# RG-LRU gates as 64 by 64 blocks with the backward halves exchanged, and gate activations that wait for the scans

## The chip, the cores and the metric

The kernel runs on one core of a Trainium2 chip. The metric is the device time of one execution in microseconds (us), taken on the slowest core, which is here the only one.

## The reference

Two sequences of 256 tokens with 1024 features each, `x_prompt` and `x_sample`, go through the same trunk of two layers. A layer is a half SwiGLU block, a mixer and another half SwiGLU block, each added to the scaled input and followed by a layer norm. The mixer of the first (even) layer is an mLSTM beside an RG-LRU, that of the second (odd) layer an HGRN2 beside a retention. The change lies in the RG-LRU, cut here to what matters:

```python
def rglru_direction(x, w_a, b_a, w_x, b_x, lam):      # 16 blocks of 64 by 64
    xb = x.reshape(B, L, LRU_BLOCKS, LRU_BDIM)
    r = sigmoid(einsum('blnc,ncd->blnd', xb, w_a).reshape(B, L, W) + b_a)
    i = sigmoid(einsum('blnc,ncd->blnd', xb, w_x).reshape(B, L, W) + b_x)
    log_a = -LRU_C * r * softplus(-lam)
    a = exp(log_a)
    b = sqrt(-expm1(2.0 * log_a)) * i * x
    _, h = associative_scan(_linear_combine, (a, b), axis=1)   # h_t = a_t * h_(t-1) + b_t
    return h

def rglru_mixer(u, g, ...):
    x = dw_conv(u, conv_w, conv_b)                    # 4 taps
    h_f = rglru_direction(x, w_a[0], ...)
    h_b = flip(rglru_direction(flip(x, 1), w_a[1], ...), 1)
    return (h_f + h_b) * gelu(g)
```

## The kernel before

Features lie on the 128 partitions, and the 512 tokens of both sequences lie on the free axis, so a feature vector of 1024 is eight tiles of 128 by 512. Six stages follow each other: ffn, even mixer, ffn, ffn, odd mixer, ffn. Weights come from memory in slots of 128 by 1024, loaded by SP into two buffers `raw`. ACT copies a slot to a rounded type (`split`, L1196, into `wh`), POOL subtracts that from the original (`lo`, L449, into `wl`), and PE multiplies with both halves, three matmuls of 128 by 512 per block of 128 by 128 (`proj`, L545 to L547; in the stage of the change mostly `proj_late`, L527, L528 and, for the rest `wl`, L533). A slot can be split only when PE has used up the one before it in the same buffer.

The even stage (`even` of each engine) first runs a loop over eight tiles t of 128 channels. In it PE does three projections per tile: `ev_m` (mLSTM input, bank 0), `ev_u` (RG-LRU input, bank 1) and `ev_g` (RG-LRU gate, bank 2). After the second one PE does `inner(t - 1)`, small matmuls of the mLSTM (L800 queries, L811 gate rows, L823 values), and then `lru_gates(t)`, L787 to L794. These are four fp32 matmuls with a 128 by 128 weight that holds two 64 by 64 blocks on its diagonal and zeros elsewhere, one for each of two gates g (recurrence and input) and two directions d (forward and backward), into the banks 5, 3, 4 and 7. SP loads the blocks into `lbd` (L414 to L419) when the semaphore `lg_mm` has counted the four gates of the tile before.

ACT's order in a tile t (written out by hand, L1409 to L1434): copy of `ev_m`'s result (`inner_in`, L1387), `split`, copy of `ev_u`'s result (`lru_in`, L1365), `split`, query and value copies, then `gates(t)` (four tanh, L1373; a sigmoid is worked out as (tanh + 1) / 2), `decay(t)` (two exp into `la`, two tanh, L1345 to L1356), the third `split`, `decay_root` (one square root over both directions, L1337), `silu` and `gelu` (L1343). `gates(t)` starts only when `mix_done` has counted t, the finished outputs of tile t - 1, because it writes `th`, the one tile that holds the gates, the roots and the scans' results.

DVE's order in a tile t (L1928 to L1943): the mLSTM convolution of four taps (`conv`, L1859 to L1869), then ix = (ix + 1) * x in one instruction for both directions (L1937), the RG-LRU convolution of tile t + 1 (`lru_conv`, the same `conv`, three of its instructions at L1863), at t = 2 and 4 the centring of two value tiles (`value_centre`, L1911 to L1913), `scaled_input` (L1882 and L1883, which need ACT's root), four scans of 256 steps (L1888, L1889), `recurrent_out` (L1893 to L1899: sum of both directions L1894, product with gelu L1896, rounded cast into `yhB` L1897, subtraction into `ylB` L1898, which counts `mix_done`), and the block weights of the mLSTM for tile t + 1 (`weights`, L1915 to L1923). For the last tile `recurrent_out` stands later. `step` makes DVE wait for its own instruction before the next one.

After the loop the gate rows of the mLSTM are finished: ACT and DVE work through a short chain (L1953 to L1967) whose last result is `gi`, and PE's 16 passes of L883, which spread `gi` over the partitions, wait for it by the semaphore `g_done`. PE's attention work of the mLSTM follows (among it L893, whose result DVE reads in L2003).

The names are: `th` with root = `th[:, 0]` and ix = `th[:, 1]`, each of two directions of 512; `la` the decays; `lx` the RG-LRU convolution's result and `lum` its input; `hbias` and `sp` per-channel constants of the gates; `gelu_of(t)` the gelu tile; `lt_done` the count of the gate tanh. The trace names the tiles `sb_th`, `sb_la` and so on.

Of the kernel before, what the change touches and what calls it, by code (L numbers as in the profile page):

```python
# [13 lines left out]
F32 = mybir.dt.float32  # L14
F32R = mybir.dt.float32r
U8 = mybir.dt.uint8
ALU = mybir.AluOpType
ACT = mybir.ActivationFunctionType

P = 128  # L20
SEQS, L = 2, 256
T = SEQS * L
# [3 lines left out]
KD = D // P  # L26
# [38 lines left out]
def build(nc, a):  # L65
# [67 lines left out]
    yhB = sb("yhB", [P, KD, T], F32R, ma)  # L133
    ylB = sb("ylB", [P, KD, T], F32R, ma)
# [20 lines left out]
    lx = sb("lx", [P, SEQS, L], F32, e1)  # L155
    lum = sb("lum", [P, SEQS, L + PAD + 1], F32, e1)
    lbd = sb("lbd", [P, 4, P], F32, e1)
# [71 lines left out]
    with ExitStack() as ctx:  # L229
        ps = ctx.enter_context(nc.psum_tensor("ps", [P, 8, T], F32))  # L230

        def sem(name):
            return ctx.enter_context(nc.semaphore("s_" + name))
# [30 lines left out]
            sem(n) for n in ("rows_a", "g_done", "marg_done", "thr_done", "gT_mm", "gT_ev"))  # L264
        mb_mm, part_in, qk_mm, t_done, e_done, s_done = (
            sem(n) for n in ("mb_mm", "part_in", "qk_mm", "t_done", "e_done", "s_done"))
        den_mm, abs_done, dmax_done, att_done, z_done = (
            sem(n) for n in ("den_mm", "abs_done", "dmax_done", "att_done", "z_done"))

# [57 lines left out]
        def gelu_of(t):  # L327

            return lgl if t < KD - 1 else lg7
# [188 lines left out]
        def _(pe):  # L518
# [264 lines left out]
            def even(n0, st, rest):  # L783
# [3 lines left out]
                def lru_gates(t):  # L787
                    pe.wait_ge(lx_done, t + 1)
                    pe.wait_ge(bd_in, 32 * (t + 1))
                    for g, bank in enumerate(LRU_BANKS):  # L790
                        if t >= 1:
                            pe.wait_ge(lt_done, 4 * t - 3 + g)
                        pe.matmul(ps[:, bank, :], lbd[:, g, :], lx[:].rearrange("p s t -> p (s t)"),
                                  start=True, stop=True).then_inc(lg_mm, 1)  # L794

                def inner(t):

# [393 lines left out]
        def _(act):  # L1191
# [131 lines left out]
            def even(n0):  # L1323
# [41 lines left out]
                    act.activation(lum[:, :, 2:2 + L], seqs(ps[:, 1, :]), ACT.Copy).then_inc(lu_ev, 1)  # L1365

                def gates(t):
                    if t >= 1:
                        act.wait_ge(mix_done, t)
                    for g in range(2):  # L1370
                        for d in range(2):
                            act.wait_ge(lg_mm, 4 * t + 2 * g + d + 1)
                            act.activation(th[:, g, d, :], ps[:, LRU_BANKS[2 * g + d], :], ACT.Tanh, scale=0.5,  # L1373
                                           bias=hbias[:, (2 * g + d) * KD + t:(2 * g + d) * KD + t + 1]).then_inc(lt_done, 1)
# [252 lines left out]
        def _(dve):  # L1627
            steps = [0]

            def step(ins, n=None):  # L1630


                steps[0] += 1
                ins.then_inc(step_done, 1)
                dve.wait_ge(step_done, steps[0] + loop[0])
# [236 lines left out]
            def even(n0):  # L1872
# [12 lines left out]
                def scans(t):  # L1885
                    for q in range(SEQS):
                        c = slice(q * L, (q + 1) * L)
                        dve.tensor_tensor_scan(ix[:, 0, c], la[:, 0, c], root[:, 0, c], 0.0, ALU.mult, ALU.add)  # L1888
                        ins = dve.tensor_tensor_scan(ix[:, 1, c][:, ::-1], la[:, 1, c][:, ::-1],  # L1889
                                                     root[:, 1, c][:, ::-1], 0.0, ALU.mult, ALU.add)  # L1890
                    step(ins)

                def recurrent_out(t):  # L1893
                    step(dve.tensor_tensor(ix[:, 0, :], ix[:, 0, :], ix[:, 1, :], ALU.add))  # L1894
                    dve.wait_ge(gelu_done, t + 1)
                    step(dve.tensor_tensor(ix[:, 0, :], ix[:, 0, :], gelu_of(t)[:], ALU.mult))  # L1896
                    step(dve.tensor_copy(yhB[:, t, :], ix[:, 0, :]))  # L1897
                    dve.tensor_tensor(ylB[:, t, :], ix[:, 0, :], yhB[:, t, :].bitcast(F32),  # L1898
                                      ALU.subtract).then_inc(mix_done, 1)  # L1899

                def lru_conv(t):
# [27 lines left out]
                for t in range(KD):  # L1929
                    if t >= 1:  # L1930
                        dve.wait_ge(c_done, t)
                    dve.wait_ge(u_ev, t + 1)
                    conv(um[:, t % 2, :, :], cv, "ml_cw", None, t).then_inc(c_lin, 1)
                    dve.wait_ge(lt_done, 4 * t + 4)
                    dve.wait_ge(lx_done, t + 1)
                    x_ = lx[:].rearrange("p s t -> p (s t)")[:, None, :].to_broadcast([P, 2, T])
                    dve.scalar_tensor_tensor(ix, ix, 1.0, x_, ALU.add, ALU.mult).then_inc(lix_done, 1)  # L1937
                    dve.wait_ge(lix_done, t + 1)
                    if t < KD - 1:
                        lru_conv(t + 1)  # L1940
                    if t in (2, 4):
                        value_centre(t // 2 - 1)
                    if t < KD - 1:  # L1943
                        scaled_input(t)
                        scans(t)
                        recurrent_out(t)
                        if t >= 1:
                            weights(t + 1)
# [317 lines left out]
def _layout(v):  # L2266

    def cols(w):
        return np.asarray(w).reshape(-1, P).T

    def slots(w, kh, tiles):

        k, m = w.shape
        w = w.reshape(kh, k // P // kh, P, m // P, P).transpose(3, 0, 2, 1, 4)[tiles]
        return w.reshape(len(tiles) * kh, P, -1)

    v = {k: np.asarray(w) for k, w in v.items()}
    x_in = np.concatenate([v["x_prompt"][0], v["x_sample"][0]], 0).T.reshape(KD, P, T)
    ffn = [(v["ffn_a_w_in"][0], v["ffn_a_w_out"][0]), (v["ffn_b_w_in"][0], v["ffn_b_w_out"][0]),
           (v["ffn_a_w_in"][1], v["ffn_a_w_out"][1]), (v["ffn_b_w_in"][1], v["ffn_b_w_out"][1])]  # L2280
    pairs = [t for j in range(FT) for t in (j, FT + j)]
    def u(t):
        return [2 * KD + t] if t < KD else []

    ev = slots(v["ev_w_in"][0], 1, u(0) + [0, 3 * KD] + u(1) + [i for t in range(1, KD) for i in [t] + u(t + 1) + [
        3 * KD + t]] + list(range(KD, 2 * KD)))
    evo = slots(v["ev_w_out"][0], 2, list(range(KD)))
    z, f = ev[3 * KD:], evo[1::2]
    ev = np.concatenate([ev[:3 * KD], z[0:2], f[0:5], z[2:4], f[5:6], z[4:6], f[6:7], z[6:8], f[7:8]])
    def inner(h):  # L2290
        return [part * KD + h for part in range(5)]

    def turn(part, r):
        return [(5 + part) * KD + HT * r + z for z in range(HT)]

    od = inner(0)
    for h in range(HG):
        n = inner(h + 1) if h < HG - 1 else turn(0, 0) + turn(1, 0)
        od += [n[0], 7 * KD + h, n[1], 8 * KD + h] + n[2:]
    od = slots(v["od_w_in"][0], 1, od + [t for r in range(1, NH) for t in turn(0, r) + turn(1, r)])  # L2300
    odo = slots(v["od_w_out"][0], 2, list(range(KD)))
    f, at = odo[0::2], 5 + 7 * HG - 1
    od = np.concatenate([od[:at]] + [w for r in range(NH) for w in (od[at + 4 * r:at + 4 * r + 4], f[2 * r:2 * r + 2])])
    every = list(range(KD))
    con, pmask, sel, gsel, odc = _host_constants()
    vec = np.concatenate([cols(v[n]) for n in (
        "ln_g", "ln_b", "ml_conv_w", "ml_conv_b", "ml_norm_g", "lru_conv_w", "lru_conv_b", "lru_b_a", "lru_b_x",
        "lru_lambda", "hg_lb_logits", "hg_norm_g", "ret_norm_g")], 1)
    w4 = np.stack([v[n].reshape(KD, P, 4) for n in ("ml_wq", "ml_wk", "ml_wv")]).transpose(2, 0, 1, 3)
    wg = np.stack([v["ml_w_ig"][0, 0], v["ml_w_fg"][0, 0], v["ml_w_ig"][0, 1], v["ml_w_fg"][0, 1]], 1)  # L2310
    wg = wg.reshape(3, KD, 32, 1, 4, 4 * NH).repeat(4, 3).reshape(3, KD, P, 4, 4 * NH).transpose(2, 0, 1, 4, 3)
    wkr = v["ml_wk"].reshape(KD, 32, 1, 16).repeat(4, 2).reshape(KD, P, 4, 4).transpose(1, 0, 2, 3)
    gb = np.zeros((P, 2), np.float32)
    for row in range(4):
        for g, name in enumerate(("ml_b_ig", "ml_b_fg")):
            gb[CW * row:CW * row + NH, g] = v[name][0, row // 2]
    lru = np.stack([v["lru_w_a"][0, 0], v["lru_w_a"][0, 1], v["lru_w_x"][0, 0], v["lru_w_x"][0, 1]], 2)
    out = {
        "x_in": x_in, "con": con, "vec": vec, "pmask": pmask, "sel": sel, "odc": odc, "w4": w4,
        "wgs": wg, "wkr": wkr, "gb": gb, "gsel": gsel, "w_lru": lru,  # L2320
        "w_in": np.concatenate([slots(w, 1, pairs) for w, _ in ffn]),
        "w_out": np.concatenate([slots(w, 2, every) for _, w in ffn]),
        "w_ev": ev, "w_evo": evo[0::2],
        "w_od": od, "w_odo": odo[1::2],
    }
    return {k: np.ascontiguousarray(w) for k, w in out.items()}
# [15 lines left out]
```

## Time and profile before

| what | value |
|---|---|
| three runs | 2490.56, 2490.62, 2491.01 us; median 2490.62 |
| profiled execution | 2490.46 us, of which the span from first to last instruction is 2488.6 |
| mean granted clock of TensorE | 0.997 |
| PE busy | 2439.9 us (98% of the span) |
| DVE busy | 1318.2 us (53%) |
| ACT busy | 890.9 us (36%) |
| POOL busy | 1052.1 us (42%) |
| read from HBM | 216.35 MB, 88 GB/s written and read over the span |

Busy shares are averages over all six stages, and a matmul counts as busy from its issue, also while it runs behind others. Times inside the trace count from the first instruction of the span. An instruction's row gives its start, its duration, engine, line, operation, output and inputs, and the shape; "x4" means that four of them follow in one group, and a bracket at the end is the idle time of the engine before it with the instruction that ended it.

### The profile page before, as it was taken

How to read it: one execution, taken by the hardware profiler on the slowest of the kernel's cores; microseconds unless marked ns; L12 is line 12 of the kernel's file. 1: busy time of each engine (PE TensorE's matmuls, PEld its weight loads, DVE VectorE, ACT ScalarE, POOL GpSimd, SP SyncE). 2: the span in 40 equal slices, each digit the busy share in tenths (PEclk: the TensorE clock that was granted, in tenths of full speed). 3: DMA queues.
4: the chain of work that ended last, by engine and by line, in shares of the span. 5: the costliest groups of instructions: out<-in, count | busy, mean ns of one | idle time of the engine just before them, and what ended most of it. 6: DMA issues, size and time to landing. Idle time of an engine off the chain costs nothing.

```text
span 2488.6 us, 35226 instructions
## 1 busy us (share of the span) xinstructions
PE 2439.9 (98%) x13108; PEld 1998.2 (80%) x13108; DVE 1318.2 (53%) x1530; ACT 890.9 (36%) x1162; POOL 1052.1 (42%) x490
## 2 busy tenths in 40 slices
PE   8999999998999999999999999999999999999998
PEld 7888887676777888888888888777777887888887
DVE  3333448887876333245333246678887557433335
ACT  3222226784434222214222215445554333322212
POOL 6444444332235444445444445333332334444443
PEclk9999999999999999999999999999999999999999
DMA  5323222221112232332222332222222222223322
GB/s 167 100 93 103 98 87 75 75 72 60 57 63 84 94 95 98 102 101 77 93 97 97 105 107 78 85 77 73 82 77 69 73 80 85 85 95 98 105 93 81
DMA packets 63892, 219.89 MB, mean 88 GB/s; under 512 B 10951, under 2 KB 15047, under 8 KB 63664
## 3 DMA queue, kind: packets, MB, share of 16 engines
q1 hardware_dynamic: 63120, 216.03, 26.5%
q0 software_dynamic: 672, 2.44, 0.3%
q8 instruction: 73, 1.20, 0.2%
q14 instruction: 27, 0.22, 0.0%
HBM read 216.35 MB, written 2.10 MB: 88 GB/s over the span
## 4 chain that ended last, share of the span: by engine, by line
PE 83%; DVE 10%; ACT 3%; issue 2%; POOL 1%; DMA 0%; ACTq 0%; DVEq 0%; POOLq 0%
PE ps L545 24%; PE ps L547 24%; PE ps L546 24%; DVE sb_x L1788 1%; PE ps L1023 1%; POOL sb_wl L449 1%; DVE sb_th L1889 1%; DVE sb_x L1780 1%; DVE sb_Up L2067 1%; PE ps L527 1%; PE ps L883 1%; PE ps L528 1%; PE ps L533 1%; PE ps L731 1%; PE ps L727 1%
## 5 line engine op out<-in xcount | busy, mean ns | idle before, releaser
L449 POOL TENSOR_TENSOR sb_wl<-sb_raw,sb_wh 128x1024 fp32r<-128x1024 f32 (+1 forms) x376 | 975.0, 2594 | 1380.9 <-ACT sb_wh L1196 1368.4
L1196 ACT ACTIVATE sb_wh<-sb_raw 128x1024 fp32r<-128x1024 f32 (+1 forms) x376 | 419.1, 1115 | 1306.6 <-PE ps L547 1242.8
L545 PE MATMUL ps<-sb_xh,sb_wh 128*128 128x512 f32 x1936 | 765.4, 395 | 0.8 <-DVE sb_rq L2153 0.5
L547 PE MATMUL ps<-sb_xl,sb_wh 128*128 128x512 f32 x1936 | 754.1, 390 | 0.0
L546 PE MATMUL ps<-sb_xh,sb_wl 128*128 128x512 f32 x1936 | 753.8, 389 | 0.0
L545 PEld LDWEIGHTS ps<-sb_xh,sb_wh 128*128 128x128 f32 x1936 | 363.4, 188 | 79.8 <-issue 3.1
L547 PEld LDWEIGHTS ps<-sb_xl,sb_wh 128*128 128x128 f32 x1936 | 363.4, 188 | 76.1
L546 PEld LDWEIGHTS ps<-sb_xh,sb_wl 128*128 128x128 f32 x1936 | 363.6, 188 | 74.9 <-issue 1.7
L1692 DVE SCALAR_TENSOR_TENSOR sb_hf<-sb_sg,ps 128x512 f32<-128x512 f32 x88 | 60.5, 687 | 585.6 <-PE ps L547 564.3
L545 PE MATMUL ps<-sb_hh,sb_wh 128*128 128x512 f32 x616 | 239.7, 389 | 0.8 <-POOL sb_wl L449 0.8
L547 PE MATMUL ps<-sb_hl,sb_wh 128*128 128x512 f32 x616 | 239.7, 389 | 0.0
L546 PE MATMUL ps<-sb_hh,sb_wl 128*128 128x512 f32 x616 | 239.6, 389 | 0.0
L1697 DVE TENSOR_TENSOR sb_hl<-sb_hf,sb_hh 128x512 f32 x88 | 227.5, 2586 | 10.8
L545 PEld LDWEIGHTS ps<-sb_hh,sb_wh 128*128 128x128 f32 x616 | 115.6, 188 | 25.3 <-issue 1.2
L546 PEld LDWEIGHTS ps<-sb_hh,sb_wl 128*128 128x128 f32 x616 | 115.6, 188 | 24.1
L547 PEld LDWEIGHTS ps<-sb_hl,sb_wh 128*128 128x128 f32 x616 | 115.6, 188 | 23.9
L1733 DVE TENSOR_TENSOR sb_x<-sb_x,ps 128x512 f32 (+1 forms) x30 | 20.6, 688 | 165.8 <-PE ps L547 164.6
L527 PE MATMUL ps<-sb_xh,sb_wh 128*128 128x512 f32 x208 | 84.4, 406 | 1.3 <-ACT sb_wh L1196 1.3
L528 PE MATMUL ps<-sb_xl,sb_wh 128*128 128x512 f32 x208 | 81.2, 390 | 0.0
L1741 DVE TENSOR_TENSOR sb_lt<-sb_lt 128x512 f32<-128x512 f32 x30 | 78.9, 2630 | 1.0
L576 PE MATMUL ps<-sb_xh,sb_wh 128*128 128x256 f32 x192 | 52.4, 316 | 16.5 <-POOL sb_wl L449 8.4
L1542 ACT ACTIVATE sb_KQ<-sb_Lo 128x512 f32<-128x512 f32 x56 | 36.1, 644 | 90.0 <-DVE sb_Up L2116 73.8
(343 smaller groups left out, 3004.8 us busy)
## 6 DMA issues: line engine op xcount, KB each, us to landing
sb_raw<-w_in SPq DMA_DIRECT2D x176, 512.0 KB, 3.6
sb_raw<-w_out SPq DMA_DIRECT2D x64, 704.0 KB, 4.0
sb_raw<-w_od SPq DMA_DIRECT2D x80, 512.0 KB, 3.6
sb_raw<-w_ev SPq DMA_DIRECT2D x40, 512.0 KB, 3.7
sb_raw<-w_evo SPq DMA_DIRECT2D x8, 512.0 KB, 3.6
sb_raw<-w_odo SPq DMA_DIRECT2D x8, 512.0 KB, 3.5
sb_x<-x_in SPq DMA_DIRECT2D x8, 256.0 KB, 6.6
out<-sb_x SPq DMA_DIRECT2D x16, 128.0 KB, 1.8
```

The lines of the kernel that those rows point to most:

```text
L449: pool.tensor_tensor(wl[:, sl.par, 0:n], raw[:, sl.par, 0:n], wh[:, sl.par, 0:n].bitcast(F32), ALU.subtract).then_inc(lo_done, 1)
L527: pe.matmul(out, w_h, rh(k), start=k == 0, stop=False)
L528: pe.matmul(out, w_h, rl(k), start=False, stop=False)
L545: pe.matmul(out, w_h, rh(k), start=start and k == 0, stop=False)
L546: pe.matmul(out, w_l, rh(k), start=False, stop=False)
L547: mm = pe.matmul(out, w_h, rl(k), start=False, stop=stop and k == kt - 1)
L576: return pe.matmul(out[z][:, part(q)], w[:, sls[z].par, k * P:(k + 1) * P], x_[:, k, part(q)], start=start, stop=stop)
L1196: act.activation(wh[:, sl.par, 0:kt * P], raw[:, sl.par, 0:kt * P], ACT.Copy).then_inc(hi_done, 1)
L1542: act.activation(halves(KQ_l, 1 << l)[0], halves(Lo[:], 1 << l)[0], ACT.Copy)
L1692: dve.scalar_tensor_tensor(hf[:, b, :], sg[:, b, :], 0.5, ps[:, 2 * b + 1, :], ALU.mult, ALU.mult).then_inc(glu_done, 1)
L1697: dve.tensor_tensor(hl[:, bass.ds(j, 1), :].rearrange("p a t -> p (a t)"), hf[:, b, :], hh_j.bitcast(F32), ALU.subtract).then_inc(h_done, 1)
L1741: dve.tensor_tensor(Q, Q, sq, ALU.add).then_inc(sq_done, 1)
```

## The change

Three things are changed in the eight tiles of the even stage.

On PE the four gate matmuls of a tile become eight: for each gate and direction one for each block of 64 channels, which uses a 64 by 64 quarter of the array. The forward ones (d = 0) read the partitions of a half and write the same half. The backward ones (d = 1) write the other half, so that the backward gates of the upper 64 channels stand on the lower partitions and the other way round. The waits for `lt_done` are made per gate pair, not per gate.

On DVE what belongs to the backward direction meets the forward layout in two places. ix of the backward direction reads `lx` from the other half, in two instructions of 64 partitions, with one of 128 by 512 for the forward direction. The sum of both directions becomes two additions of 64 partitions, each with one input from the other half. The product with gelu is written into the gelu tile in place of `ix`, and cast and subtraction read it there.

The waits: the first two gate tanh of a tile wait for the scans of the tile before (`scan_done`), the last two for the product (`sum_out`), no longer for the finished output (`mix_done`). On the host the per-channel vectors of the backward direction (two biases and lambda) are turned by halves.

```diff
@@ -264,6 +264,7 @@
+        scan_done, sum_out = sem("scan_done"), sem("sum_out")
@@ -787,11 +788,15 @@
                 def lru_gates(t):
                     pe.wait_ge(lx_done, t + 1)
                     pe.wait_ge(bd_in, 32 * (t + 1))
-                    for g, bank in enumerate(LRU_BANKS):
+                    for g in range(2):
                         if t >= 1:
-                            pe.wait_ge(lt_done, 4 * t - 3 + g)
-                        pe.matmul(ps[:, bank, :], lbd[:, g, :], lx[:].rearrange("p s t -> p (s t)"),
-                                  start=True, stop=True).then_inc(lg_mm, 1)
+                            pe.wait_ge(lt_done, 4 * t - 2 + 2 * g)
+                        for d in range(2):
+                            for b in range(2):
+                                i, o = 64 * b, 64 * (b ^ d)
+                                mm = pe.matmul(ps[o:o + 64, LRU_BANKS[2 * g + d], :], lbd[i:i + 64, 2 * g + d, i:i + 64],
+                                               lx[i:i + 64].rearrange("p s t -> p (s t)"), start=True, stop=True)
+                            mm.then_inc(lg_mm, 1)
@@ -1365,9 +1370,9 @@
                 def gates(t):
-                    if t >= 1:
-                        act.wait_ge(mix_done, t)
                     for g in range(2):
+                        if t >= 1:
+                            act.wait_ge(sum_out if g else scan_done, t)
                         for d in range(2):
                             act.wait_ge(lg_mm, 4 * t + 2 * g + d + 1)
@@ -1888,14 +1893,18 @@
-                    step(ins)
+                    ins.then_inc(scan_done, 1)
+                    dve.wait_ge(scan_done, t + 1)
 
                 def recurrent_out(t):
-                    step(dve.tensor_tensor(ix[:, 0, :], ix[:, 0, :], ix[:, 1, :], ALU.add))
+                    dve.tensor_tensor(ix[0:64, 0, :], ix[0:64, 0, :], ix[64:P, 1, :], ALU.add)
+                    step(dve.tensor_tensor(ix[64:P, 0, :], ix[64:P, 0, :], ix[0:64, 1, :], ALU.add))
                     dve.wait_ge(gelu_done, t + 1)
-                    step(dve.tensor_tensor(ix[:, 0, :], ix[:, 0, :], gelu_of(t)[:], ALU.mult))
-                    step(dve.tensor_copy(yhB[:, t, :], ix[:, 0, :]))
-                    dve.tensor_tensor(ylB[:, t, :], ix[:, 0, :], yhB[:, t, :].bitcast(F32),
+                    out = gelu_of(t)
+                    dve.tensor_tensor(out[:], ix[:, 0, :], out[:], ALU.mult).then_inc(sum_out, 1)
+                    dve.wait_ge(sum_out, t + 1)
+                    step(dve.tensor_copy(yhB[:, t, :], out[:]))
+                    dve.tensor_tensor(ylB[:, t, :], out[:], yhB[:, t, :].bitcast(F32),
                                       ALU.subtract).then_inc(mix_done, 1)
@@ -1933,8 +1942,11 @@
-                    x_ = lx[:].rearrange("p s t -> p (s t)")[:, None, :].to_broadcast([P, 2, T])
-                    dve.scalar_tensor_tensor(ix, ix, 1.0, x_, ALU.add, ALU.mult).then_inc(lix_done, 1)
+                    x_ = lx[:].rearrange("p s t -> p (s t)")
+                    dve.scalar_tensor_tensor(ix[:, 0, :], ix[:, 0, :], 1.0, x_, ALU.add, ALU.mult)
+                    dve.scalar_tensor_tensor(ix[0:64, 1, :], ix[0:64, 1, :], 1.0, x_[64:P], ALU.add, ALU.mult)
+                    dve.scalar_tensor_tensor(ix[64:P, 1, :], ix[64:P, 1, :], 1.0, x_[0:64], ALU.add,
+                                             ALU.mult).then_inc(lix_done, 1)
@@ -2303,6 +2315,14 @@
+    def backward_turned(w):
+
+        w = w.reshape(2, KD, 2, P // 2)
+        return np.stack([w[0], w[1][:, ::-1]])
+
+    for n in ("lru_b_a", "lru_b_x", "lru_lambda"):
+        v[n] = backward_turned(v[n])
```

## Rows read from the trace of the kernel before

**Rows 1.** The page's part 4: the chain that ended last, shares by engine.

```profile
PE 83%; DVE 10%; ACT 3%; issue 2%; POOL 1%; DMA 0%; ACTq 0%; DVEq 0%; POOLq 0%
```

**Rows 2.** Waits from 404 to 592 us: total us, times, longest us.

```profile
ACT sb_th L1373 <- DVE sb_ylB L1898: 29.6, 7, 6.2
DVE sb_th L1882 <- ACT sb_th L1337: 21.9, 6, 7.2
...
PE ps L883 <- DVE sb_gi L1967: 7.8, 1, 7.8
...
PE ps L800 <- ACT sb_um L1387: 1.7, 3, 0.7
PE ps L527 <- ACT sb_wh L1196: 1.3, 1, 1.3
```

**Rows 3.** The chain in order of time, 540 to 600 us: start, us, what.

```profile
540.93 2.43 ACT sb_th L1373 x4
...
556.83 2.75 DVE sb_th L1896
559.60 2.47 DVE sb_yhB L1897
...
565.28 0.76 DVE sb_cv L1863
...
584.44 5.95 PE ps L883 x16
```

**Rows 4.** PE's timeline, 533 to 541 us, and L793 from the source view.

```profile
534.81 0.41 PE L811 MATMUL ps<-sb_k_all,sb_gw 128*32 128x256 f32 x2
534.82 0.41 PE L811 MATMUL ps<-sb_um,sb_gw 128*32 128x256 f32 x2
535.05 0.39 PE L811 MATMUL ps<-sb_k_all,sb_gw 128*32 128x256 f32 x2
...
536.37 3.60 PE L793 MATMUL ps<-sb_lx,sb_lbd 128*128 128x512 f32 x8
...
L793 PE MATMUL ps<-sb_lx,sb_lbd x64: 590/592/595, 403.9 to 561.7; 128*128 128x512 f32 x64
```

**Rows 5.** DVE's and POOL's timeline in tile 6, 545 to 562 us.

```profile
545.90 2.33 DVE L1863 SCALAR_TENSOR_TENSOR sb_lx<-sb_lum,sb_vec,sb_lx 128x512 f32<-128x512 f32 x3
...
551.12 1.23 DVE L1882 SCALAR_TENSOR_TENSOR sb_th<-sb_la,sb_th 128x1024 f32<-128x1024 f32 x1 [2.89 <-ACT sb_th L1337]
...
548.78 2.40 POOL L449 TENSOR_TENSOR sb_wl<-sb_raw,sb_wh 128x1024 fp32r<-128x1024 f32 x1 [8.89 <-ACT sb_wh L1196]
556.54 5.23 POOL L449 TENSOR_TENSOR sb_wl<-sb_raw,sb_wh 128x1024 fp32r<-128x1024 f32 x2 [5.36 <-ACT sb_wh L1196]
```

**Rows 6.** ACT's timeline in tile 6: third split and square root.

```profile
547.66 1.04 ACT L1196 ACTIVATE sb_wh<-sb_raw 128x1024 fp32r<-128x1024 f32 x1
...
550.02 1.06 ACT L1337 ACTIVATE sb_th<-sb_th 128x1024 f32<-128x1024 f32 x1
```

**Rows 7.** Waits of DVE alone from 426.03 to 566.04 us.

```profile
DVE sb_th L1882 <- ACT sb_th L1337: 12.0, 4, 3.4
```

**Rows 8.** DVE's scans and ix: timeline rows, and L1937's source view.

```profile
553.63 0.69 DVE L1888 TENSOR_TENSOR_SCAN sb_th<-sb_la,sb_th 128x256 f32<-128x256 f32 x1
554.25 0.67 DVE L1889 TENSOR_TENSOR_SCAN sb_th<-sb_la,sb_th 128x256 f32<-128x256 f32 x1
...
582.48 1.38 DVE L1962 TENSOR_TENSOR_SCAN sb_g<-sb_con,sb_gf 36x256 f32<-36x256 f32 x2
...
L1937 DVE SCALAR_TENSOR_TENSOR sb_th<-sb_th,sb_lx x8: 1218/1220/1226, 410.1 to 565.9; 128x1024 f32<-128x1024 f32 x8
```

**Rows 9.** DVE's timeline at two places under a subtraction of POOL.

```profile
395.65 2.77 DVE L1863 SCALAR_TENSOR_TENSOR sb_lx<-sb_lum,sb_vec,sb_lx 128x512 f32<-128x512 f32 x1
...
459.07 1.81 DVE L1912 TENSOR_SCALAR sb_vmean<-sb_vmean 128x4 f32<-128x4 f32 x1
```

**Rows 10.** DVE's timeline at 592 us, behind the stretch of gi.

```profile
592.09 0.48 DVE L2003 SCALAR_TENSOR_TENSOR sb_Ef<-ps,sb_gT,sb_con 128x256 f32<-128x256 f32 x1 [2.53 <-PE ps L893]
```

## The prediction, made before the changed kernel was run

> **What bounds the kernel now.** I read the page first: PE has 83% of the chain that ended last [rows 1], so a cheaper matmul looks like time won. But the change touches one stage, the eight LRU tiles of the even mixer, so the next view is the waits of that stretch. There the reader should see two engines waiting for each other: ACT's gate tanh (L1373) waits 29.6 us for DVE's output (L1898), and DVE's L1882 waits 21.9 us for ACT's square root (L1337). PE waits 3.0 us for ACT in small pieces, and once for long: 7.8 us, behind the tiles, in L883 for gi [rows 2].
>
> The chain in order of time shows the loop [rows 3]. ACT's tanh for tile 6 starts at 540.93, when tile 5's output is written; ACT works through tanh, exp, tanh, split and square root until 551.08 [rows 3, 6], and DVE takes over at 551.12 with L1882 [rows 5], then scans, sum, product (L1896, 2.75 us) and cast (L1897, 2.47 us). PE stands nowhere in it until L883 at 584.44. In the same tile PE's gates run from 536.37 to 539.97 [rows 4], done before ACT comes to them at 540.93. So the stage ends when this loop of ACT and DVE ends, and PE stands still until gi comes.
>
> Why are product and cast so long? POOL's two subtractions of weights run from 556.54 to 561.77, and a DVE instruction that starts under one ends after it. The third subtraction of a tile (548.78, 2.40 us) costs nothing now: DVE's convolution had ended at 548.23 (three products, 2.33 us, from 545.90), and DVE was waiting 2.89 us for ACT [rows 5]. That free place matters below.
>
> **PE's edit.** A tile's gates are four fp32 matmuls of two passes each: 3.60 us from the first start to the last end, the last pass lasting 0.59, so seven steps of 0.43, and eight are 3.44 us [rows 4]. After: 16 quarter passes. L811 shows 32-column matmuls four abreast in one bank: four start at 534.81 and 534.82, their second passes 0.24 later [rows 4]. If quarters do the same, it is four beats of 0.43 and some 0.2 for entering and leaving: 1.9 us, 1.5 less per tile. On the path this is worth 0, because ACT, not PE, is late at the gates. Two abreast, it is 3.4 us, no change; one at a time, 6.9 us, which is a rival.
>
> **ACT's edit.** The first two tanh wait for the scans, the last two for the product, no longer for cast and subtraction. From tanh to the end of the root ACT takes 10.15 us [rows 3, 6]; without the first pair (half of 2.43) it is 8.9 us from the product on. DVE after the product has a cast (0.5), then subtraction, block weights and convolution (4.0, from 562.07 to 566.04 [rows 3]), the new ix (2.1, below) and the next convolution (0.5 and 2.33): 9.4 us, and 11.4 with the collision below. So DVE arrives at L1882 after the root and no longer waits. From the end of the first scans (426.03) to the end of the last convolution (566.04) its waits are 12.0 us, in four tiles [rows 7]. This goes: **-12.0**. Nothing is then left of DVE's idle time there, so each thing added to DVE counts in full; what is late next is DVE itself. SP's block loads wait for the gates' count, which comes no later within a tile; they and the weight loads keep their number and order, and no queue issues more.
>
> **DVE's edit.** The sum becomes two instructions of 64 partitions, and ix three of 512 elements in place of one of 1024. Fewer partitions do not make them shorter: two scans on 36 partitions take 1.38 us, one on 128 takes 0.69 [rows 8]. What does one of a row of them cost? Scans that start at the same partition follow each other after 0.62 us (553.63, 554.25). The two of L1962 are the only row with two start partitions, 0 and 64: 0.69 each, no overlap [rows 8]. The Trainium skill's page "VectorE: DVE Perf Modes", section "Two Vector instructions with no wait between them", says that an instruction whose operands start in another group of 32 partitions than the last one's is held until all earlier ones have finished; by it the sum below goes by 0.70, without it by 0.60. This trace agrees for scans; no run here shows it for an addition. I take 0.70 from the nearer row, L1962. The sum then costs 0.70 more in each of seven tiles (0 to 6): **+4.9**. ix takes 3 x 0.70 + 0.03 to the next = 2.13 instead of 1.22 + 0.03 [rows 8], 0.88 more in six tiles (1 to 6): **+5.3**. Bounds: 0.60 each, if they overlap, takes 3.0 off; if reading across halves takes as long as 1024 elements (1.25), the 32 instructions add 17. The product written into gelu's tile has the same length.
>
> **POOL's third subtraction.** It starts when the split before the root ends (548.70) and lasts as long as table load and root [rows 5, 6]. In the changed order DVE is then inside ix or the next convolution. Such an instruction does get caught: under POOL a convolution's product took 2.77 us at 395.65 [rows 9], against 0.76 free [rows 3]: 2.0 lost. In four tiles (1, 3, 5, 6) this is new: **+8.0**. In tiles 2 and 4 a tiny L1912 is already caught, 1.81 us [rows 9]; a larger one costs 0.2 more, twice: **+0.4**. Bounds: 0, if it misses, and 8.4.
>
> **Sum** at the end of the last convolution, which releases silu, exp and the rest of the way to gi: -12.0 + 4.9 + 5.3 + 8.0 + 0.4 = +6.6 us. Behind it nothing changes: from 566.04 to L883 at 584.44 [rows 3] ACT and then DVE do what they did. The last ix lies in DVE's wait of 7.2 us, the longest of L1882 [rows 2]. The last tile's longer sum comes before 592.09, where DVE waits 2.53 us for PE [rows 10]; that covers its 0.7, which would count if the cover were gone. How PE takes up work after its stall may move 1 us either way. The profiled execution took 2490.46 us, 1.86 more than its span; the median of the runs is 2490.62. 2490.46 + 6.6 = **2497.1 us**, slower by 0.27%. A measurement of this kernel can tell about 0.2% (5 us) from no change.
>
> **Rivals.**
> *The third subtraction misses* (not slower). Its place is beside a DVE that still waits for the root; then the 8.4 go, and the sum is -12.0 + 10.2 = -1.8: 2488.7 us. With the 0.60 price it is -4.8, 2485.7, and with a cheaper way round POOL's pair a little less. It decides if DVE reaches L1882 before the root ends. For it: that is so in four tiles now [rows 7]. Against it: by the count above DVE has 9.4 us of work where ACT has 8.9. 0.24.
> *Crossing halves is slow*: up to 1.25 each, 6.6 + 17 = +23.6, 2514. No row speaks for it, and none shows two inputs of one instruction in different halves. 0.08.
> *The quarters run one after another*, the packing does not happen: 16 passes of 0.43 instead of eight, 3.4 more per tile, 27 in eight tiles, less the 3.0 that PE waits for ACT there [rows 2]: +24, 2514.5. L811 speaks against it. 0.05.
>
> **How the numbers follow.** The forecast has 0.63. Its own range is 2493 to 2503: below, the 0.60 price or half the collisions; above, instructions of 0.85 (32 x 0.15 = 4.8). To leave out no more than 2 in 10, the range takes in the rival that misses and stops short of the two slow ones: 2487 to 2506. Slower by over 0.2%: four fifths of the forecast and the two slow rivals, 0.63. Within 0.2%: the rest of the forecast and most of the first rival, 0.27. Faster by over 0.2%: the first rival's better end, 0.10.
>
> **What would show it.** Right: L1882 no longer waits for L1337 in tiles 1 to 6; L1373 still waits for DVE, now for the scans; one instruction of ix or convolution of some 2.8 us per tile, under POOL; four quarter passes that start within 0.1 us; L883 still waiting 7 to 8 us for gi, but near 591. Wrong: DVE still waiting for ACT in the loop, the new instructions far from 0.70, or gates on PE longer than 3.4 us.

## The result, and the profile after

The changed kernel takes 2499.09 us (median; 2498.22 to 2499.65) against 2491.01 for the kernel before in the same comparison: ratio 1.0033, 95% interval 1.0023 to 1.0043, 8.1 us slower. The forecast was 2497.1, slower by 0.27%. The span grew from 2488.6 to 2496.4 us, at a mean granted clock of 0.995.

The waits of the changed kernel from 404 to 602 us answer to [rows 2] (line numbers have moved by 1 to 12):

```profile
ACT sb_th L1378 <- DVE sb_th L1894: 28.2, 7, 6.2
...
DVE sb_th L1887 <- ACT sb_th L1342: 8.3, 2, 6.6
PE ps L528 <- ACT sb_wh L1201: 7.7, 4, 2.7
...
PE ps L888 <- DVE sb_gi L1979: 6.4, 1, 6.4
ACT sb_th L1378 <- DVE sb_lgl L1904: 6.2, 7, 0.9
```

ACT still waits for DVE, somewhat longer than before: 28.2 us for the scans and 6.2 for the product, in place of 29.6 for the output. DVE waits for the root (L1887, before L1882) only in tiles 0 and 7. Between the first scans and the last convolution (425.95 to 573.38 us) no wait of DVE's is left, where there were 12.0 us [rows 7]. That stretch took 147.4 us against 140.0 before.

Where did the freed 12.0 us go, and 7.4 more? DVE's groups by line in the two stretches show it. First before, 426.03 to 566.04 us (busy us, mean ns of one | idle before):

```profile
L1889 DVE TENSOR_TENSOR_SCAN sb_th<-sb_la,sb_th 128x256 f32<-128x256 f32 x13 | 15.0, 1156 | 0.0
L1863 DVE SCALAR_TENSOR_TENSOR sb_lx<-sb_lum,sb_vec,sb_lx 128x512 f32<-128x512 f32 x18 | 13.5, 752 | 0.6
L1896 DVE TENSOR_TENSOR sb_th<-sb_th,sb_lgl 128x512 f32<-128x512 f32 x7 | 13.0, 1860 | 0.2
L1897 DVE CAST sb_yhB<-sb_th 128x512 fp32r<-128x512 f32 x7 | 11.1, 1590 | 0.2
L1894 DVE TENSOR_TENSOR sb_th<-sb_th 128x512 f32<-128x512 f32 x7 | 8.8, 1252 | 0.2
...
L1888 DVE TENSOR_TENSOR_SCAN sb_th<-sb_la,sb_th 128x256 f32<-128x256 f32 x12 | 8.1, 677 | 0.2
L1882 DVE SCALAR_TENSOR_TENSOR sb_th<-sb_la,sb_th 128x1024 f32<-128x1024 f32 x6 | 7.4, 1225 | 12.1 <-ACT sb_th L1337 12.0
L1883 DVE TENSOR_TENSOR sb_th<-sb_th 128x1024 f32<-128x1024 f32 x6 | 7.4, 1225 | 0.2
...
L1912 DVE TENSOR_SCALAR sb_vmean<-sb_vmean 128x4 f32<-128x4 f32 x2 | 3.6, 1810 | 0.1
```

Then the changed kernel, 425.95 to 573.38 us:

```profile
L1868 DVE SCALAR_TENSOR_TENSOR sb_lx<-sb_lum,sb_vec,sb_lx 128x512 f32<-128x512 f32 x18 | 25.6, 1425 | 0.6
L1893 DVE TENSOR_TENSOR_SCAN sb_th<-sb_la,sb_th 128x256 f32<-128x256 f32 x12 | 20.9, 1738 | 0.2
L1894 DVE TENSOR_TENSOR_SCAN sb_th<-sb_la,sb_th 128x256 f32<-128x256 f32 x13 | 19.4, 1488 | 0.0
...
L1888 DVE TENSOR_TENSOR sb_th<-sb_th 128x1024 f32<-128x1024 f32 x6 | 11.4, 1907 | 0.2
L1887 DVE SCALAR_TENSOR_TENSOR sb_th<-sb_la,sb_th 128x1024 f32<-128x1024 f32 x6 | 7.3, 1220 | 0.1
L1904 DVE TENSOR_TENSOR sb_lgl<-sb_th,sb_lgl 128x512 f32<-128x512 f32 x7 | 4.8, 693 | 0.2
...
L1900 DVE TENSOR_TENSOR sb_th<-sb_th 64x512 f32<-64x512 f32 x7 | 4.8, 687 | 0.2
L1901 DVE TENSOR_TENSOR sb_th<-sb_th 64x512 f32<-64x512 f32 x7 | 4.8, 685 | 0.1
...
L1906 DVE CAST sb_yhB<-sb_lgl 128x512 fp32r<-128x512 f32 x7 | 3.0, 427 | 0.2
...
L1921 DVE TENSOR_SCALAR sb_vmean<-sb_vmean 128x4 f32<-128x4 f32 x2 | 0.3, 170 | 0.1
```

A mean far over the free price marks instructions that stood under POOL. The convolution of `lx` rose from 13.5 to 25.6 us: 12.1 more in six tiles, 2.0 each. POOL's pair of subtractions, which used to catch product and cast (13.0 and 11.1 us), now catches the scans and, in tiles 2 and 4, L1888 (L1883 before); product and cast fell to 4.8 and 3.0.

DVE's timeline of the changed kernel in one tile, and POOL's beside it, show the same by instruction (start, us):

```profile
545.56 0.69 DVE L1904 TENSOR_TENSOR sb_lgl<-sb_th,sb_lgl 128x512 f32<-128x512 f32 x1
...
550.61 0.69 DVE L1946 SCALAR_TENSOR_TENSOR sb_th<-sb_th,sb_lx 128x512 f32<-128x512 f32 x1
551.31 0.69 DVE L1947 SCALAR_TENSOR_TENSOR sb_th<-sb_th,sb_lx 64x512 f32<-64x512 f32 x1
552.01 0.68 DVE L1948 SCALAR_TENSOR_TENSOR sb_th<-sb_th,sb_lx 64x512 f32<-64x512 f32 x1
552.73 0.55 DVE L1870 TENSOR_SCALAR sb_lx<-sb_lum,sb_vec 128x512 f32<-128x512 f32 x1
553.31 4.35 DVE L1868 SCALAR_TENSOR_TENSOR sb_lx<-sb_lum,sb_vec,sb_lx 128x512 f32<-128x512 f32 x3
557.58 1.22 DVE L1887 SCALAR_TENSOR_TENSOR sb_th<-sb_la,sb_th 128x1024 f32<-128x1024 f32 x1
...
561.28 2.78 DVE L1893 TENSOR_TENSOR_SCAN sb_th<-sb_la,sb_th 128x256 f32<-128x256 f32 x1
563.99 2.81 DVE L1894 TENSOR_TENSOR_SCAN sb_th<-sb_la,sb_th 128x256 f32<-128x256 f32 x1
566.83 0.69 DVE L1900 TENSOR_TENSOR sb_th<-sb_th 64x512 f32<-64x512 f32 x1
567.53 0.68 DVE L1901 TENSOR_TENSOR sb_th<-sb_th 64x512 f32<-64x512 f32 x1
```

```profile
552.98 2.57 POOL L450 TENSOR_TENSOR sb_wl<-sb_raw,sb_wh 128x1024 fp32r<-128x1024 f32 x1 [9.41 <-ACT sb_wh L1201]
560.73 5.52 POOL L450 TENSOR_TENSOR sb_wl<-sb_raw,sb_wh 128x1024 fp32r<-128x1024 f32 x2 [5.18 <-ACT sb_wh L1201]
```

The three products of the convolution, 2.33 us when free [rows 5], take 4.35 beside the subtraction of 552.98. DVE comes to L1887 at 557.58, and ACT's root had then been ready for 2.3 us:

```profile
554.21 1.06 ACT L1342 ACTIVATE sb_th<-sb_th 128x1024 f32<-128x1024 f32 x1
```

PE's gates became as short as the diff suggests. PE's timeline has 1.95 us where there were 3.60 [rows 4], and PE then waits for ACT's splits (L528 above, 7.7 us against 1.3):

```profile
540.14 1.95 PE L797 MATMUL ps<-sb_lx,sb_lbd 64*64 64x512 f32 x16
```

The timeline from 540.13 to 540.2 us alone shows the first four passes. A pass lasts at most 0.64 us, so the four start within some 0.02 us of each other:

```profile
540.14 0.66 PE L797 MATMUL ps<-sb_lx,sb_lbd 64*64 64x512 f32 x4
```

The chain in order of time ends the stage as before, 7.6 us later than [rows 3]:

```profile
591.48 0.49 DVE sb_gi L1979
592.01 5.81 PE ps L888 x16
```

### The profile page after: what moved, and what is told of

Read it like the earlier page. It is cut to its first block, busy times and chain, and to the rows that moved or that the text cites. A ratio compares the mean times of both kernels' runs of the same rounds, so it can differ in the third digit from the quotient of the medians.

```text
span 2496.4 us, 35385 instructions
## 1 busy us (share of the span) xinstructions
PE 2435.6 (98%) x13172; PEld 1993.0 (80%) x13172; DVE 1335.3 (53%) x1554; ACT 891.2 (36%) x1162; POOL 1055.8 (42%) x490
## 4 chain that ended last, share of the span: by engine, by line
PE 83%; DVE 11%; issue 2%; ACT 2%; POOL 1%; DMA 0%; ACTq 0%; DVEq 0%; POOLq 0%; SPq 0%
PE ps L546 24%; PE ps L548 24%; PE ps L547 24%; DVE sb_lx L1868 1%; DVE sb_th L1893 1%; PE ps L1028 1%; DVE sb_th L1894 1%; DVE sb_x L1793 1%; POOL sb_wl L450 1%; DVE sb_Up L2079 1%; PE ps L528 1%; PE ps L888 1%; DVE sb_x L1785 1%; PE ps L529 1%; PE ps L728 1%
## 5 line engine op out<-in xcount | busy, mean ns | idle before, releaser
L528 PE MATMUL ps<-sb_xh,sb_wh 128*128 128x512 f32 x208 | 84.7, 407 | 8.0 <-ACT sb_wh L1201 7.7
```

What stands on the lines that cost most here:

```text
L528: pe.matmul(out, w_h, rh(k), start=k == 0, stop=False)
```

## The experiments

Theory: the loop became DVE's, so what the change adds to DVE and what POOL holds up there counts in full, and this is more than the freed wait. Rivals: PE's quarters cost time, the earlier waits do by themselves, or crossing halves does. Each run is compared with the kernel before on the same chip (2490.9 to 2491.3 us).

**Only the moved waits.** Gates, ix and sum stay as they were; the tanh wait for scans and product.

```diff
-                    if t >= 1:
-                        act.wait_ge(mix_done, t)
                     for g in range(2):
+                        if t >= 1:
+                            act.wait_ge(sum_out if g else scan_done, t)
```

> The moved waits without the rest: four full gate matmuls, one ix, one sum as before; the gate tanh wait for the scans and for the product, which is written into gelu's tile. Theory (the loop becomes DVE's: its 12.0 us of waiting go, POOL's third subtraction now catches a convolution, +8.8, and the pair +1.0): about -2.5 us against before, between -5 and 0, with one convolution instruction of some 2.8 us in each of tiles 1 to 6. Rival (the loss of the changed kernel comes from the earlier waits, not from the extra instructions): slower than before by 5 us or more.

Measured: 2487.76 us, ratio 0.9986 [0.9977, 0.9996], 3.5 us faster. Of each engine in the window from 426 to 546 us (the columns are the length, then busy time of PE, PEld, DVE, ACT and POOL, the granted clock, DMA share and GB/s):

```profile
426.00:546.00 120.00, 120.00 (x528) 88.62 (x527) 117.17 (x129) 99.70 (x122) 42.35 (x16) 1.00 0.25 78
```

and DVE's timeline of one convolution:

```profile
543.76 4.35 DVE L1864 SCALAR_TENSOR_TENSOR sb_lx<-sb_lum,sb_vec,sb_lx 128x512 f32<-128x512 f32 x3
```

The convolution is caught here too, once in each of tiles 1 to 6. So the earlier waits are not what is slow; even with the collision they gain: from the end of the first scans to the end of the last convolution of `cv` it is 136.6 us against 140.0 before. PE has no gap left in this kernel, which had not been expected: two engines, DVE and PE, are full at once.

**Only the exchange.** The changed kernel, with the tanh waiting for `mix_done` as before.

```diff
                 def gates(t):
+                    if t >= 1:
+                        act.wait_ge(mix_done, t)
                     for g in range(2):
-                        if t >= 1:
-                            act.wait_ge(sum_out if g else scan_done, t)
```

> Quarter matmuls, two additions and three instructions of ix as in the change, but the gate tanh wait for the finished output of the tile before, as they did. Theory: the longer sum counts in seven tiles, 4.8 us; ix is hidden in the tiles where DVE still waits for the root and counts only in tiles 2 and 4, 1.7 us; DVE's wait for the root stays, and no convolution is caught by POOL's third subtraction. Together +3 to +7 us against before. Rival (only the combination with the moved waits is slow): within 1 us of before.

Measured: 2497.10 us, 1.0025 [1.0015, 1.0035], 5.8 us slower. Its waits of DVE from 426 to 566 us, and the long instructions of its timeline, have the forecast form: no convolution is caught (the 18 products of `lx` take 13.5 us, as before), and the wait for the root is 3.5 us shorter than [rows 7], the longer ix of four tiles (4 x 0.88):

```profile
DVE sb_th L1887 <- ACT sb_th L1342: 8.5, 4, 2.5
```

**Only the quarters on PE.** The new `lru_gates` in the kernel before; everything else stays.

> Only the gate matmuls as eight crossed quarter matmuls; waits and DVE's work as before. DVE does not exchange the halves, so the backward direction's gates belong to the other 64 channels of a tile. Theory (PE is not late at the gates): within 1 us of before, with gates of 1.95 us in place of 3.60 and DVE's waits unchanged. Rival (entering and leaving the quarters, or a clock that falls in PE's longer idle time, costs PE time): +3 us or more. Other rival (PE's saved 1.65 us per tile counts): -5 us or more.

Measured: 2491.42 us, 1.0002 [0.9992, 1.0011]. The gates take 1.95 us, DVE's wait for the root stays at 12.0 us. Part of PE's saved time shows as longer waits of PE for ACT from 426 to 566 us (4.4 us at the projections and 4.1 at the queries, where there were 1.3 and 1.7). The quarters neither cost nor give anything here.

**The changed kernel without the third subtraction.**

```diff
-                    los(EV_SLOTS, KD, n0, KD, begun=True)
+                    for j in range(2, 24):
+                        lo(KD, Slot(n0, 0, 2, j), 8 if j >= 8 and j % 3 == 2 else None)
...
```

> The changed kernel, with POOL's third subtraction of tiles 1 to 6 cut to 8 of 1024 columns; the rest of those six slots' low halves is left out. Theory (a convolution is caught for 2.0 us in each of six tiles, and DVE bounds the loop): 10 to 12 us faster than the changed kernel, so 2487 to 2489 us, convolutions of 0.76 throughout. Rival (DVE would wait for ACT's root or for PE instead): less than 4 us faster than the changed kernel.

Measured: 2486.46 us, 12.6 us faster than the changed kernel, a little more than forecast; 12.1 of it are the six catches (25.6 us of convolutions against 13.5). No convolution is longer than 0.76 us, and DVE's wait for the root is 0.2 us in all: DVE still bounds the loop.

**The kernel before without the third subtraction**, the same edit.

> The kernel before, with POOL's third subtraction of tiles 1 to 6 cut to 8 of 1024 columns; the rest of those six slots' low halves is left out. Theory (in this order the third subtraction lies in DVE's wait for the root in tiles 1, 3, 5 and 6, and catches only a tiny instruction in tiles 2 and 4, where the root follows 1.4 us later): 1 to 3.5 us faster than before, against 12.6 us for the same edit in the changed kernel. Rival (the subtraction costs the same in both orders, and the changed order is slow for another reason): 8 us or more faster.

Measured: 2488.95 us, 0.9991 [0.9982, 1.0001], 2.0 us faster; the interval just holds no change. The same subtraction is worth 2.0 us in the old order and 12.6 in the new one. In the old order DVE waits there anyway: without the third subtraction it waits 12.7 us for the root, with it 12.0 [rows 7].

**DVE's halves not crossed.** The changed kernel; the pairs of 64 partitions read their own half.

```diff
-                    dve.tensor_tensor(ix[0:64, 0, :], ix[0:64, 0, :], ix[64:P, 1, :], ALU.add)
+                    dve.tensor_tensor(ix[0:64, 0, :], ix[0:64, 0, :], ix[0:64, 1, :], ALU.add)
...
```

> The changed kernel, with DVE's pairs of 64 partitions reading their own half in place of the other; the exchange of halves is left out, so the backward direction's gates belong to the other 64 channels. Theory (what costs is the number of instructions, 0.70 each; crossing itself costs nothing): within 1 us of the changed kernel. Rival (the crossing costs the 0.1 us by which 0.70 is over the 0.60 of one behind the other): 1.5 to 3.5 us faster.

Measured: 2497.80 us, 1.3 us under the changed kernel, with intervals that overlap (1.0017 to 1.0036 against 1.0023 to 1.0043): between both forecasts. DVE's timeline settles what the time can't:

```profile
550.20 0.68 DVE L1946 SCALAR_TENSOR_TENSOR sb_th<-sb_th,sb_lx 128x512 f32<-128x512 f32 x1
550.80 0.68 DVE L1947 SCALAR_TENSOR_TENSOR sb_th<-sb_th,sb_lx 64x512 f32<-64x512 f32 x1
551.49 0.69 DVE L1948 SCALAR_TENSOR_TENSOR sb_th<-sb_th,sb_lx 64x512 f32<-64x512 f32 x1
```

L1947 starts 0.60 us behind L1946 when all its operands start at partition 0, and 0.70 when it reads from partition 64 (the changed kernel's rows above). L1948 starts 0.69 to 0.70 behind in both, since it starts at 64 where the one before started at 0. Crossing itself costs 0.1 us once per tile, 0.6 us in six tiles; the length of an instruction (0.68 to 0.69) is the same. The rest of the 1.3 us lies within the intervals.

**Moved waits and quarters, but ix and sum in one instruction each.** The kernel of the moved waits with the new `lru_gates`.

> The moved waits with the crossed quarter matmuls, but DVE's ix and sum as one instruction each, as before; the exchange of halves is left out, so the backward direction's gates belong to the other 64 channels. Theory (the extra instructions of the exchange cost the changed kernel 10 us, 4.8 for the sums and 5.2 for ix, and with the moved waits DVE and PE are near their bounds together): 2484 to 2489, so 10 to 15 us faster than the changed kernel and 0 to 4 faster than the moved waits alone. Rival (PE alone bounds the moved waits, so its 1.65 us per tile count in full): 2475 to 2479.

Measured: 2487.47 us, 0.9987 [0.9977, 0.9996]: 11.6 us under the changed kernel and 0.3 under the moved waits alone. The same window as above shows PE with 5.7 us to spare and DVE with as little as before:

```profile
426.00:546.00 120.00, 114.29 (x567) 83.29 (x566) 117.17 (x129) 99.37 (x122) 42.64 (x16) 1.00 0.24 77
```

So the exchange costs 11.6 us where DVE bounds the loop, and 5.8 where it waits for the root; of the 11.6, 10.0 are the added instructions (4.8 and 5.2 in the table below), and the rest was not taken apart. The quarters pay 0.3, which lies within the spread of the runs, and not the rival's 1.65 per tile. The steps add up: moved waits -3.5, quarters -0.3 and exchange +11.6 make +7.8 of the 8.1 us.

**Can the quarters be made to pay?** POOL's subtractions hold DVE for some 6 us per tile (2.0 for the convolution and 2 each for the pair's two scans, by the rows of the changed kernel), and DVE would need 3 x 1.25 to make them itself. Two runs let DVE make those of slots 6 to 25: one ahead of `scaled_input`, one behind the scans, one behind the output. POOL takes over again at slot 26. The first is made from the changed kernel:

```diff
+                def low(j):
+                    sl = Slot(n0, 0, 2, j)
+                    dve.wait_ge(lo_done, sl.n + 2)
+                    dve.wait_ge(hi_done, sl.n + 3)
+                    dve.tensor_tensor(wl[:, sl.par, 0:KD * P], raw[:, sl.par, 0:KD * P],
+                                      wh[:, sl.par, 0:KD * P].bitcast(F32), ALU.subtract).then_inc(lo_done, 1)
...
+                        if t >= 1:
+                            low(3 * t + 5)
                         scaled_input(t)
                         scans(t)
+                        low(3 * t + 6)
                         recurrent_out(t)
+                        low(3 * t + 7)
```

> The changed kernel, with the subtractions of weights in this loop (slots 6 to 25) made by DVE in place of POOL: one before the root's multiplication, one behind the scans, one behind the output. Theory (while POOL subtracts, DVE's instructions with both inputs in SBUF stand still, some 6 us per tile; made by DVE the three take 3 x 1.25): DVE's tile gets 2.4 us shorter, and the quarters keep PE's tile at some 20.5, so 12 to 18 us faster than the changed kernel, 2481 to 2487. Rival (DVE bounds the loop, so work added to it lengthens it): 20 us or more slower than the changed kernel.

Measured: 2479.41 us, 0.9952 [0.9936, 0.9969]: 19.7 us faster than the changed kernel, somewhat more than forecast, and 11.5 faster than the kernel before. DVE's timeline in one tile, and the window:

```profile
520.62 1.22 DVE L1926 TENSOR_TENSOR sb_wl<-sb_raw,sb_wh 128x1024 fp32r<-128x1024 f32 x1
...
526.04 0.67 DVE L1900 TENSOR_TENSOR_SCAN sb_th<-sb_la,sb_th 128x256 f32<-128x256 f32 x1
526.74 1.22 DVE L1926 TENSOR_TENSOR sb_wl<-sb_raw,sb_wh 128x1024 fp32r<-128x1024 f32 x1
...
538.30 2.33 DVE L1874 SCALAR_TENSOR_TENSOR sb_lx<-sb_lum,sb_vec,sb_lx 128x512 f32<-128x512 f32 x3
```

```profile
426.00:546.00 120.00, 118.93 (x591) 88.38 (x590) 116.77 (x167) 104.39 (x126) 0.00 (x0) 1.00 0.26 82
```

Scans and convolutions are back at their free lengths, and PE is nearly full again, now with shorter tiles. The second run does the same with the full gates and the moved waits.

> The moved waits alone (full gate matmuls, one ix, one sum), with the same subtractions made by DVE. Theory (with the moved waits alone PE already works without a gap from 426 to 566 us, so PE is the bound there and relief of DVE is worth nothing): 2486 to 2489, within 1.5 us of the moved waits alone. Rival (DVE still bounds it): 8 us or more faster than the moved waits alone.

Measured: 2486.32 us, 0.9981 [0.9972, 0.9991], 1.4 us under the moved waits alone, with intervals that overlap. PE has no gap from 426 to 550 us, while DVE's busy time fell to 107.97:

```profile
426.00:550.00 124.00, 124.00 (x547) 92.23 (x546) 107.97 (x148) 104.24 (x124) 0.00 (x0) 1.00 0.25 79
```

With PE as the bound, relief of DVE is worth almost nothing; in the changed kernel, where DVE is the bound, the same relief gives 19.7 us. Of these, 11.6 only make up for what the exchange costs there; against the quarters without the exchange (2487.47 us) 8.1 are left. The quarters and the exchange together are, with the relief, worth 2486.32 - 2479.41 = 6.9 us.

## Why the prediction was right

The sign, the size and the mechanism came out as forecast. The median lies 2.0 us over the forecast of 2497.1: 0.8 of it arose in the stretch of the table, 0.2 behind it, 0.5 comes from the start, since the forecast went up from 2490.46 and the kernel before had a median of 2491.01 in this comparison, and 0.4 was not located. Measured from the end of one DVE instruction to the end of the next over the stretch of [rows 7], by the groups above:

| term | forecast | measured | how |
|---|---|---|---|
| DVE's wait for the root | -12.0 | -12.4 | 12.0 of wait gone; L1887 now also starts some 0.1 us ahead of its predecessor's end |
| two additions | +4.9 | +4.8 | 1.42 us in place of 0.73, seven tiles |
| three instructions of ix | +5.3 | +5.2 | 2.12 us in place of 1.25, six tiles |
| third subtraction | +8.4 | +8.8 | `lx` convolution +12.1, L1912 -3.3 |
| POOL's pair | 0 | +1.0 | scans +17.2, L1888 +4.0; product -8.2, cast -8.1, additions' share -3.9 |
| sum | +6.6 | +7.4 | 147.4 against 140.0 |

The pair's share of the additions is what they took over 0.73 us each before (9.0 - 7 x 0.73). From the end of the last convolution to the start of L888 (18.63 us against 18.40) another 0.2 us came, and the span grew by 7.8.

- **PE's edit worth nothing**: right; the quarters alone differ by 0.2 us, inside the interval, and four passes do run abreast, 1.95 us for the forecast 1.9.
- **DVE no longer waits**: right, in tiles 1 to 6. The step that decided the rival of the missing subtraction, 9.4 us of work on DVE against 8.9 on ACT, held. In tile 6, from the product's end at 546.25, DVE needs 11.3 us to L1887 (11.4 was forecast with the collision), and ACT's root ends after 9.0. Without the collision's 2.0 the margin is some 0.3 us.
- **0.70 for an instruction in another half**: right; the run with uncrossed halves shows the 0.60 beside it. The rule of the Trainium skill, page "VectorE: DVE Perf Modes", section "Two Vector instructions with no wait between them", is borne out beyond scans: the additions and the instructions of ix were held (they started only when the one before had ended) wherever a start changed its group of partitions, and the one where none did (L1947 of that run) was not.
- **The third subtraction catches a convolution**: right in place and size, in tiles 2 and 4 as well. Forecast there was 0.2 us more each than the old catch of L1912; measured are 2.0 for the convolution in place of 1.6 for L1912 (1.81 against 0.17), so 0.4 each.
- **Mis-sized**: POOL's pair. The sum has no term for it, and it took 1.0 us more. What it catches changed from product and cast to scans and, in tiles 2 and 4, L1888.
- **Too wide**: the bound of 3.0 us for a price of 0.60. It counts all 32 instructions; only one that follows another of its row can start earlier, 7 of the sums and 12 of ix, so 1.9. The 1.5 to 3.5 us expected by the rival of the run with uncrossed halves are too wide for the same reason.
- **One sign missed**: L888 waited 6.4 us for gi, not 7 to 8. The time goes by when gi is ready, and that came 7.6 us later.
- **Slow crossing and serial quarters**, the two slow rivals, are excluded by rows: 0.68 to 0.69 us for a crossing instruction, and 1.95 us for sixteen passes.

## What to carry to other kernels

Ask what the cover is before counting an added instruction: the exchange cost 5.8 us while DVE waited for ACT, and 11.6 once the same change had removed that wait; one subtraction on POOL went from 2.0 to 12.6. When a wait in a loop of two engines is taken away, list what ran inside it, on other engines too. And a cheaper operation pays only where its engine bounds the loop: the quarters gave 0.3 us beside a full DVE, and with DVE's relief the kernel became 11.5 us faster than before, 6.9 of them by quarters and exchange together. What the quarters alone are worth then was not run.

## What was not expected of the hardware

Work moved onto the busiest engine made the loop faster. A subtraction of 1024 columns takes POOL 2.4 to 2.8 us in the loop before, up to 3.4 in the changed one, and DVE 1.22. While POOL makes one, a convolution, scan, product or cast of DVE that starts under it ends after it, which costs DVE some 2.0 us, more than making it itself. In the Trainium skill, page "SBUF — State Buffer", section "SBUF: two separate sides", this is a port pair that DVE and GpSimd lock for a whole instruction. The traces agree: convolutions, scans, products and casts that started under POOL's instruction all ended after it.

The prediction put this as holding for any DVE instruction, and it does not. In the run with only the exchange a reduction, L1920, started under a subtraction of 460.02 to 462.61 us and kept its 1.21 us, while the tiny L1921 behind it, 0.17 when free, was held to the end:

```profile
460.25 1.21 DVE L1920 TENSOR_REDUCE sb_vmean<-sb_vT 128x4 f32<-128x1024 f32 x1
461.49 1.14 DVE L1921 TENSOR_SCALAR sb_vmean<-sb_vmean 128x4 f32<-128x4 f32 x1
```

In the kernel before, L2003, which reads one operand from PSUM, ran under a subtraction from 592.75 on in 0.47 to 0.48 us, as long as it takes without one [rows 10].

The granted clock fell inside the loop of the changed kernel, which it did not before. These are two windows of its PE, DVE, ACT and POOL (columns as above):

```profile
473.00:496.00 23.00, 20.29 (x96) 14.48 (x95) 22.50 (x26) 17.98 (x22) 8.05 (x3) 0.93 0.19 64
...
519.00:541.00 22.00, 19.31 (x89) 14.31 (x91) 21.50 (x28) 17.97 (x22) 5.66 (x4) 0.92 0.16 53
```

In each of them PE had stood still for 2.7 us ahead of a projection:

```profile
482.45 0.47 PE L528 MATMUL ps<-sb_xh,sb_wh 128*128 128x512 f32 x1 [2.71 <-ACT sb_wh L1201]
```

About 1.2 us later the projection's matmuls start 0.43 us apart in place of 0.23, for some 3 us: half the rate, the lower of the two clock levels (1.2 GHz). That the standstill brings this about is not shown: the run with uncrossed halves stood still for 2.6 us at the same two places, and its granted clock stayed at 1.00. That run also bounds the cost: its stretch takes 146.6 us against 147.4, and 0.6 of the difference is L1947, so the two falls cost at most some 0.2 us with DVE as the bound. Whether they would cost more with PE as the bound was not tried.
